# The first feed-forward unit of a two-block kernel: the norm's inverse root multiplied in PSUM behind the up projection

### What is the reference?

```python
def _rms(x, w, eps=1e-6):
    y = x * lax.rsqrt(jnp.mean(x * x, axis=-1, keepdims=True) + eps)
    return y * w
...
# h: 256 tokens and 2 ahead of them, 1024 channels; FF = 2816
u = _rms(h, norm_ffn_w) @ w_up                 # 1024 -> 2 * 2816
u = _causal_dwconv(u, ffn_dw_w, ffn_dw_b)      # 3 taps over tokens
h = h + (silu(u[..., :FF]) * u[..., FF:]) @ w_down
```

### What does the change do?

The input of the first up projection becomes the residual times the norm's weight, without the inverse root, and its parts are made tile by tile behind the residual add. The sum of squares is made by products with ones (`norm_sum_of_two`, inside `split_raw`), ScalarE takes one root over all tokens, and VectorE one reciprocal. Every tile of the up projection is multiplied by it in place in PSUM, on VectorE, and ScalarE's first tap waits for that. The order of VectorE's work in a group is new. On GpSimd two additions of squares are put behind a weight half.

```diff
 # TensorE
-            token_sum_of_two(TQ, "ffn1")
-            inverse_spread(4, TQ)
             def ffn(up, down, width, count):
-                if up == "up1":
-                    split_chunk(up, 0, 0, width, first=INPUTS["ffn1"] * KB)
-                else:
-                    split_raw(up, "ffn2", x_high, x_low, width)
+                raw_high = ffn_high if up == "up1" else x_high
+                split_raw(up, "ffn" + up[-1], raw_high, x_low, width)
 # ScalarE
-            squares_of_sum("mix_out1", lambda t: res[:, t, Q0:T1], "up1")
-            token_roots(slice(0, 3), col("eps6"))
-            x_high_parts(x_high, sq, TQ, NORMS["ffn1"] * KB)
+            squares_of_sum("mix_out1", lambda t: res[:, t, Q0:T1], "up1", ffn_high, "norm_ffn_w")
+            root_of_mean(4, TQ, D, "eps6", root[:, 0:TQ], rooted)
...
-                        sc.wait_ge(tile_done, STREAM.done(phase, i, t))
+                        sc.wait_ge(scaled, n.next(scaled))
                         act_fn(taps[:, 4 * (g % 2) + e, :], ps[:, bk, 0:SEQ], ACT.Identity, tap0,
 # VectorE
-            add_tiles("mix_out1", lambda t: res[:, t, Q0:T1], TQ, "up1")
-            token_inverses(2, 3)
-            norm(TQ, lambda k: res[:, k, Q0:T1], lambda k: sq[:, k, 0:TQ], "norm_ffn_w", ps[:, 4, P:])
-            x_low_parts(x_low, sq, x_high, TQ, "ffn1")
+            add_tiles("mix_out1", lambda t: res[:, t, Q0:T1], TQ, "up1", ffn_high, x_low, "norm_ffn_w", "ffn1")
+            inverse_root(TQ, 2)
...
+                def scale(e):
+                    t, b, _ = tile_at(e)
+                    ve.wait_ge(tile_done, STREAM.done(phase, i, t))
+                    ve.tensor_tensor(ps[:, b, 0:TQ], ps[:, b, 0:TQ], rinv[:, 0:TQ], ALU.mult).then_inc(scaled, 1)
...
-                for e in range(4):                 # per tile: taps 1 and 2; for e >= 2 the gated product;
-                    ...                            # behind tiles 1 and 3 a weight half
+                scale(0)
+                convolve(0)
+                scale(1)
+                convolve(1)
+                scale(2)
+                behind(phase, i, tile_at(1)[0] // 2, "up1")
+                convolve(2)
+                scale(3)
+                gated(2)
+                convolve(3)
+                gated(3)
+                behind(phase, i, tile_at(3)[0] // 2, "up1")
 # GpSimd
-                if up == "up1":
-                    add_squares("ffn1", 5, 7, width)
-                    low_g(up, 0, 0)
-                else:
-                    low_g(up, 0, 0)
-                    add_squares("ffn2", 5, 7, width)
+                low_g(up, 0, 0)
+                add_squares("ffn" + up[-1], 5, 7, width)
                 low_g(up, 0, 1)
```

More of the change, by code:

```diff
@@ L42 @@
 LOG_MIN = 2.0 ** -63
-NORMS = {"mix1": 0, "mem": 1, "ffn1": 2, "mix2": 3, "out": 4}
+NORMS = {"mix1": 0, "mem": 1, "mix2": 2, "out": 3}
 CW = 2 * P
@@ L166 @@
 BODY[('scalar', 'heads1')] = {'bank_full4': 4, 'max_ready': 4, 'probs_ready': 4, 'bank_full6': 4, 'bank_full7': 4}
-BODY[('scalar', 'up1')] = {'act_ready0': 2, 'tap0': 8, 'gate_act': 4, 'act_ready1': 2}
+BODY[('scalar', 'up1')] = {'scaled': 8, 'act_ready0': 2, 'tap0': 8, 'gate_act': 4, 'act_ready1': 2}
 BODY[('scalar', 'up2')] = {'gate_act': 4}
@@ L269, in blocks_kernel @@
         mixed_high = rounded("mixed_high", [P, KB, TQ], "act")
+        ffn_high = rounded("ffn_high", [P, KB, TQ], "conv")
         ya_high = rounded("ya_high", [P, KB, SEQ], "branch", 2 * KB * TQ)
@@ L380, in blocks_kernel @@
         consts_ready = sem("consts_ready")
-        squared, rooted, normed = sem("squared"), sem("rooted"), sem("normed")
+        squared, rooted, normed, scaled = sem("squared"), sem("rooted"), sem("normed"), sem("scaled")
         token_rooted, token_inverse, inverse_ready = sem("token_rooted"), sem("token_inverse"), sem("inverse_ready")
@@ L818, in _ @@
                 split_chunk("mix_out1", 0, c, TQ, x_high=mixed_high, x_low=x_high)
-            token_sum_of_two(TQ, "ffn1")
-            inverse_spread(4, TQ)
             def ffn(up, down, width, count):
-                if up == "up1":
-                    split_chunk(up, 0, 0, width, first=INPUTS["ffn1"] * KB)
-                else:
-                    split_raw(up, "ffn2", x_high, x_low, width)
+                raw_high = ffn_high if up == "up1" else x_high
+                split_raw(up, "ffn" + up[-1], raw_high, x_low, width)
                 for c in range(1, 4):
-                    split_chunk(up, 0, c, width)
+                    split_chunk(up, 0, c, width, x_high=raw_high)
                 with pe.Fori(1, 5) as i:
                     for c in range(4):
-                        split_chunk(up, i, c, width)
+                        split_chunk(up, i, c, width, x_high=raw_high)
                 for c in range(2):
-                    split_chunk(up + "_end", 0, c, width)
+                    split_chunk(up + "_end", 0, c, width, x_high=raw_high)
                 def chunk(phase, i, c, first, last):
@@ L1311, in squares_of_sum @@
                         if raw is not None:
-                            sc.activation(raw[:, t, 0:SEQ], src(t), ACT.Copy, scale=col(weight, t)).then_inc(x_high_ready, 1)
+                            sc.activation(raw[:, t, 0:src(t).shape[-1]], src(t), ACT.Copy, scale=col(weight, t))\
+                              .then_inc(x_high_ready, 1)
             def tables2():
@@ L1841, in low_raw @@
                     ve.wait_ge(x_high_ready, INPUTS[which] * KB + t + 1)
-                    ve.scalar_tensor_tensor(low[:, t, 0:SEQ], dst(t), col(weight, t), raw[:, t, 0:SEQ].bitcast(F32),
+                    ve.scalar_tensor_tensor(low[:, t, 0:width], dst(t), col(weight, t), raw[:, t, 0:width].bitcast(F32),
                                             ALU.mult, ALU.subtract).then_inc(x_low_ready, 1)
@@ L1928, in group1, with tile_at, convolve @@
             def group1(phase, i, j, g):
-                for e in range(4):
+                def tile_at(e):
                     t = 4 * (g % 2) * (phase == "up1") + e
+                    return t, STREAM.bank(phase, t), taps[:, 4 * (g % 2) + e, :]
+                def scale(e):
+                    t, b, _ = tile_at(e)
+                    ve.wait_ge(tile_done, STREAM.done(phase, i, t))
+                    ve.tensor_tensor(ps[:, b, 0:TQ], ps[:, b, 0:TQ], rinv[:, 0:TQ], ALU.mult).then_inc(scaled, 1)
+                def convolve(e):
+                    t, b, acc = tile_at(e)
                     w = j + e if e < 2 else j + (FT + e - 2)
-                    b = STREAM.bank(phase, t)
-                    acc = taps[:, 4 * (g % 2) + e, :]
                     def tap(k):
@@ L1943, in group1, with gated @@
                       .then_inc(tile_read[b], 1)
[L1944 to L1950, removed]
+                def gated(e):
+                    t, b, acc = tile_at(e)
+                    ve.wait_ge(tile_read[b], STREAM.before(phase, i, t) + 1)
+                    ve.wait_ge(gate_act, n.next(gate_act))
+                    ve.tensor_tensor(branch[:, j + (e - 2), 0:SEQ], silu_g[:, 2 * (g % 2) + e - 2, :], acc, ALU.mult)\
+                      .then_inc(act_ready[g % 2], 1)
+                scale(0)
[10 more added lines that the diff above has]
+                behind(phase, i, tile_at(3)[0] // 2, "up1")
             with ve.Fori(0, 5) as i:
@@ L1968, in _ @@
             add_down("down1", lambda b: res[:, 2 * b:2 * b + 2, META:T1])
-            token_inverses(4, 4)
+            token_inverses(3, 4)
             norm(SEQ, lambda k: res[:, k, META:T1], lambda k: og[:, k, :], "norm_mix_g_2", ps[:, 4, P:])
@@ L2202, in _ @@
             add_tiles("mix_out2", lambda t: res2[:, t, :], SEQ, "cross_q", cross_high, cross_low, "norm_x_g_2", "cross")
-            inverse_root(SEQ, 2)
+            inverse_root(SEQ, 3)
             n.next(bank_full[4], 3)
@@ L2237, in _ @@
             add_tiles("cross_out", lambda t: res2[:, t, :], SEQ, "up2", x_high, x_low, "norm_ffn_g_2", "ffn2")
-            inverse_root(SEQ, 3)
+            inverse_root(SEQ, 4)
             def group2(phase, i, j, g):
@@ L2266, in _ @@
             add_down("down2", lambda b: res2[:, 2 * b:2 * b + 2, :])
-            token_inverses(5, 2)
+            token_inverses(4, 2)
             norm(SEQ, lambda k: res2[:, k, :], lambda k: xT[:, k, 0:SEQ], "final_norm_g_2", ps[:, 4, P:])
```

### What does the profiler show before the change?

The page is one execution under the profiler, slowest core; times in us unless marked ns, Lnnn a source line. Parts: engine busy times, 40 slices in busy tenths (PEclk is TensorE's granted clock), DMA queues, the critical chain, the costliest instruction groups (busy, mean ns, idle before and its releaser), DMA issues.

```text
span 1183.8 us, 24898 instructions
## 1 busy us (share of the span) xinstructions
PE 1142.3 (96%) x8962; PEld 1095.9 (93%) x8962; DVE 738.6 (62%) x1362; ACT 601.5 (51%) x1120; POOL 654.3 (55%) x455
## 2 busy tenths in 40 slices
PE   6999999999989999999899999999989999999997
PEld 6999999998889999999899999898979989999996
DVE  5675756688857777427775757576697546444322
ACT  5644444445346565337645454555535455444332
POOL 4666666660356666545654636373665436656642
PEclk9999999999989999999999999999989999999998
DMA  8443444442344545543433334233435435555541
GB/s 324 146 143 142 157 141 162 142 148 72 143 178 145 192 168 194 189 148 138 143 143 127 126 116 162 101 113 142 179 107 179 143 107 179 182 179 206 179 143 36
DMA packets 26209, 179.43 MB, mean 152 GB/s; under 512 B 2848, under 2 KB 4128, under 8 KB 4768
## 3 DMA queue, kind: packets, MB, share of 16 engines
q1 hardware_dynamic: 25856, 178.28, 42.0%
q10 hardware_dynamic: 288, 0.27, 0.1%
HBM read 177.49 MB, written 1.05 MB: 151 GB/s over the span
## 4 chain that ended last, share of the span: by engine, by line
PE 74%; DVE 11%; issue 7%; POOL 4%; ACT 2%; DVEq 0%; DMA 0%; POOLq 0%; ACTq 0%
PE ps L567 51%; PE ps L845 10%; POOL parts L417 2%; PE ps L923 2%; PE ps L662 1%; DVE act L1806 1%; DVE work L2166 1%; PE ps L633 1%; PE ps L607 1%; ACT parts L1116 1%; DVE branch L1947 1%; PE ps L916 1%; POOL res L2379 1%; DVE work L1713 1%; PE ps L690 1%
## 5 line engine op out<-in xcount | busy, mean ns | idle before, releaser
L417 POOL TENSOR_TENSOR parts<-ring,parts 128x1024 fp32r<-128x1024 f32 x208 | 513.8, 2481 | 470.7 <-ACT parts L1116 467.7
L567 PE MATMUL ps<-x_high,parts 128*128 128x256 f32 (+2 forms) x3088 | 417.6, 284 | 3.4 <-DVE glu L1982 2.0
L567 PEld LDWEIGHTS ps<-x_high,parts 128*128 128x128 f32 x3088 | 387.1, 189 | 14.4 <-issue 8.1
L1116 ACT ACTIVATE parts<-ring 128x1024 fp32r<-128x1024 f32 x324 | 323.9, 1049 | 136.9 <-PE ps L845 69.3
L417 DVE TENSOR_TENSOR parts<-ring,parts 128x1024 fp32r<-128x1024 f32 x116 | 151.8, 1308 | 127.3 <-ACT parts L1116 127.3
L567 PE MATMUL ps<-x_low,parts 128*128 128x256 f32 (+2 forms) x1520 | 214.5, 284 | 0.0
L567 PEld LDWEIGHTS ps<-x_low,parts 128*128 128x128 f32 x1520 | 196.3, 189 | 0.0
L1733 DVE SCALAR_TENSOR_TENSOR ps<-glu,table_sb,ps 128x256 f32<-128x256 f32 x232 | 93.3, 480 | 0.6 <-DVE ps L1733 0.2
L845 PE MATMUL ps<-act_high,parts 128*128 128x256 f32 x704 | 87.8, 279 | 0.0
L845 PEld LDWEIGHTS ps<-act_high,parts 128*128 128x128 f32 x704 | 85.1, 188 | 0.0
L567 PE MATMUL ps<-parts,x_high 128*128 128x256 f32 x448 | 62.3, 285 | 0.9 <-DVE work L2081 0.9
(11 more groups left out here) (330 smaller groups left out, 1660.3 us busy)
## 6 DMA issues: line engine op xcount, KB each, us to landing
ring<-weights SPq DMA_DIRECT2D x166, 1024.0 KB, 4.8
res<-h_in SPq DMA_DIRECT2D x4, 272.0 KB, 3.6
act<-mem SPq DMA_DIRECT2D x1, 1024.0 KB, 14.8
out<-xT SPq DMA_DIRECT2D x4, 256.0 KB, 2.5
table_sb<-table SPq DMA_DIRECT2D x1, 969.5 KB, 9.1
table_sb<-table ACTq DMA_DIRECT2D x1, 132.5 KB, 3.4
work<-positions ACTq DMA_DIRECT2D x1, 128.0 KB, 4.4
```

The source lines that it names most:

```text
L417: eng.tensor_tensor(parts[:, LOW - HIGH + p, cols], ring[:, slot, cols], parts[:, p, cols].bitcast(F32), ALU.subtract)\
L567: mm = pe.matmul(out, left(k), right(k), start=step_ == 0 and k == 0, stop=step_ == 2 and k == KB - 1)
L1116: sc.activation(parts[:, p, cols], ring[:, slot, cols], ACT.Copy).then_inc(split_high, 1)
```

### What were the times without the change?

| | |
|---|---|
| median of 3 runs | 1185.38 us (1184.91 to 1185.74) |
| the profiled execution, its own time | 1185.46 us |
| its span in the trace | 1183.8 us |
| mean granted TensorE clock | 0.987 |
| busy: PE (TensorE) / DVE (VectorE) / ACT (ScalarE) / POOL (GpSimd) | 1142.3 / 738.6 / 601.5 / 654.3 us |
| chain that ended last: PE / DVE / issue / POOL / ACT | 74% / 11% / 7% / 4% / 2% |
| out projection ends, first product of the up projection, first product of the down projection | 338.1, 344.1, 475.1 us |

### Faster or slower?

Slower: a run takes 0.88% more time than it did.

The changed kernel takes 1195.3 us (median of 5 runs, 1194.9 to 1199.5) against 1185.4 us (median of 5 runs too, 1184.9 to 1188.2): ratio 1.0088, with a 95% interval of 1.0076 to 1.0099, so it is slower by 0.9%. The profiled execution took 1195.3 us, with a span of 1193.7 us.

The account below looks back on a forecast made before the run. TensorE's wait was taken to bound the start, VectorE's longer group the loop. A loop loss of 23 us, less 5 absorbed and 6.5 gained ahead, made about +11 us: 1196 us, between 1184 and 1209.

Parts of the forecast that it names:

- both sides of the sum: Whole kernel: loop loss of 23 us on one side, 5 us absorbed and 6.5 us gained on the other.
- later work would absorb 5 us: Behind the loop's groups: the PSUM banks' lead and the following projection absorb about 5 of the 23 us lost.
- The gain ahead of the loop: Before the second up chunk: taking the norm off TensorE's path gives about 6.5 us back.
- The group: Up projection loop, four tiles: VectorE needs 13.3 to 14.8 us, about 14.0, against 11.7 of TensorE.
- The multiplies: VectorE, each group: four added PSUM multiplies of about 0.43 us, 1.7 us in all.
- The waits for the first tap: VectorE, each group: two tiles have nothing between multiply and ScalarE's 0.56 us tap, adding about 1.3 us of waits.
- The gated products: VectorE, each group: 3.1 us spent on gated products, 1.55 us each on the mean.
- the way to the other side: Loop: gated products shrink, a group stays near 12 us, loop loses 3 us, time 1182 us; faster by over 0.2%: 0.13.
- The loop's loss: Up projection loop: ten groups at about 14.0 us lose 23 us before anything is absorbed.

### Why the prediction came out as it did

The change moves the first feed-forward norm behind the up projection, and it was forecast to be 11 us slower, at 1196 us. It is 9.9 us slower, at 1195.3 us. The direction and the mechanism, a VectorE group longer than TensorE's, were right. But sizes were off on both sides of the sum, one step, that later work would absorb 5 us, failed, and that the total still came out is in part luck.

**The main cause.** VectorE works in a fixed order, and the multiply puts ScalarE into the middle of it: multiply, ScalarE's first tap, VectorE's other two taps. With nothing in between, VectorE stands still for 0.98 us behind each of the first two multiplies of a group, and a group of four tiles takes 13.18 us where TensorE needs 11.7. ScalarE too works in a fixed order, and makes the weight parts behind the SiLU of those tiles, so TensorE gets its weights late: over eight groups it stood still for 8.0 us by its products and 11.1 us by its weight loads, all of it for weight parts (before: 0.7 and 1.5 us). With those two multiplies merely put in a row, and no instruction added or removed, a group took 11.78 us and the kernel 1182.7 us, 12.6 us less. With the multiplies kept in number and length but with nothing waiting for them, the kernel took 1184.8 us. So it is the order of the round trips far more than the added work: of the 14.7 us that the multiplies cost in all (without them the kernel took 1180.6 us), the new place of one multiply gives back 12.6 with all the work still there. The traces agree: from the second up chunk to the first down product the changed kernel takes 138.9 us, with the two multiplies in a row 124.7, without multiplies 123.6. How much the work costs by itself is known only roughly, 2 us by the first run and 4 by the second (in which the gated products also changed their length).

**The gain ahead of the loop: 6.5 us forecast, 5.1 measured.** The second weight chunk of the up projection starts at 346.49 us, before at 351.59. The mechanism is the one forecast: TensorE no longer waits for sum, root, reciprocal and normalised input. From the end of the out projection to that chunk it takes 6.6 us (339.87 to 346.49) instead of 13.5, so 6.9 us are saved there. (Part of the 13.5 was the clock: before, the granted clock, a mean of its two levels (1.2 and 2.4 GHz), was 0.68 over 338 to 346 us and 0.86 over 346 to 352; in the changed kernel it is 1.00 in both.)

But the out projection itself ends 1.8 us later (338.11 to 339.87), and it begins only 0.1 us later (312.37 to 312.47). The forecast left out that the moved work lands in a stage that has its own deadline: ScalarE now makes raw input parts, 0.50 us each, beside the squares that it already made there, and two of them stand ahead of the weight parts of the third chunk. From its first product to that chunk the out projection takes 14.2 us instead of 13.5, 0.8 us more by the unrounded times. The runs bear this out: it is 14.2 in every trace with raw parts, and 13.5 in the one of the kernel that takes the norm in full ahead and has only the loop's multiplies. The rest, 0.9 us, is the clock behind that chunk's wait: 0.72 over 326 to 332 us, against 1.00 before. It did not fall in every trace with raw parts: with the two multiplies in a row the same wait was 2.44 us, the clock stayed at 1.00, and these 0.9 us were not lost. The length of the wait, 2.46 us where it was 0.15, says less than it seems: with the norm ahead and no raw parts it was 1.68 us, as TensorE came to it earlier there too. Rows of the changed kernel, and last the one of that run:

```profile
324.18 0.49 ACT L1309 ACTIVATE ffn_high<-res,table_sb 128x258 fp32r<-128x258 f32 x1
324.58 1.99 ACT L1113 ACTIVATE parts<-ring 128x1024 fp32r<-128x1024 f32 x2
326.71 1.20 PE L568 MATMUL ps<-mixed_high,parts 128*128 128x258 f32 x8 [2.46 <-ACT parts L1113]
...
326.04 1.20 PE L567 MATMUL ps<-mixed_high,parts 128*128 128x258 f32 x8 [1.68 <-ACT parts L1116]
```

**The group: 14.0 us forecast (13.3 to 14.8), 13.18 measured.** The multiplies were right (1.7 us forecast; 13.6 us over eight groups measured). The waits for the first tap were too short in the forecast: 1.3 us for two of them, against 2 times 0.98, as the hand-over from VectorE to ScalarE and back adds about 0.4 us to the tap's 0.56. The gated products were too long: they were carried over at 1.55 us each, and took 0.64 us in the changed kernel, 1.8 us less in a group. (With the multiplies left out and the new order kept they took 1.56 us, so what counts is where they fall beside GpSimd's work.) The forecast named shorter gated products as the way to the other side. It came true in this part, but the waits did not fold into each other, and the group did not get near 12 us.

**What absorbs the loss: 5 us forecast, nothing measured.** Here a step failed. The loss was put at 23 us for ten groups, less 5 that the lead of four PSUM banks and the down projection were to take up; no row stood behind the 5. Ten groups at 1.43 us over before (13.18 - 11.75) are 14.3 us, and the stretch from the second up chunk to the first down product, ten and a half groups, lost more than that, 15.5. Between the first and the second group TensorE waited 1.87 us for weight parts, and its granted clock over 352 to 360 us, again a mean of its two levels, was 0.79, after 1.00 over the six microseconds ahead. The down projection and all behind it took 708.3 us against 708.8, a difference smaller than that between traces of kernels that are alike there (707.8 to 710.8). The lead of the banks did not help, because, as the profile lists it, TensorE does not wait for banks: all its waits in that stretch, 11.0 us, are for weight parts, 7.7 for ScalarE's and 3.3 for GpSimd's, and a group that is late delays the parts of the next.

The clock behind the first group, windows view of the changed kernel (stretch: length, busy us of TensorE, weight loads, VectorE, ScalarE, GpSimd with counts, granted clock, DMA share, GB/s):

```profile
346.00:352.00 6.00, 6.00 (x52) 6.00 (x51) 3.46 (x8) 1.86 (x6) 0.98 (x1) 1.00 0.49 175
352.00:360.00 8.00, 6.13 (x38) 5.95 (x37) 5.78 (x10) 5.08 (x7) 3.38 (x2) 0.79 0.25 80
```

So the total was met in part by luck. The loop's loss was taken too high (23 us against 15.5), the 5 us to be absorbed hid most of that (18 net), and the gain ahead of the loop was taken too high as well (6.5 against 5.1).

### What carries over to other kernels?

Work that is moved off one engine's wait and behind another's product is paid for in the order of the engine that gets it. Write out that engine's group with each wait at its place, and compare its length with the time of the bounding engine; busy shares (VectorE was busy for 70.3 of 105.5 us, 67%, when its order set the pace together with ScalarE's) don't show it. Where a step goes to another engine and back, put the next tile's step in the gap: two multiplies in a row gave back 12.6 us here, and turned the change into a gain of 0.3% over before.

### What did the runs show of the hardware?

The same two-input operation on VectorE changes its length with where its inputs lie and what GpSimd does. A multiply of 258 columns with one input and its output in PSUM took 0.42 to 0.44 us in every run that has it; with inputs and output in SBUF it took 0.80 us on the mean in the loop (0.42 to 1.46 over the run), and the gated products, both inputs in SBUF, took 0.41 to 2.48 us. In the kernel before, a gated product that starts during GpSimd's weight half ends 0.28 us behind it (384.76 + 1.85 against 383.94 + 2.39); timeline of both engines:

```profile
383.94 2.39 POOL L417 TENSOR_TENSOR parts<-ring,parts 128x1024 fp32r<-128x1024 f32 x1 [0.72 <-ACT parts L1116]
384.76 1.85 DVE L1947 TENSOR_TENSOR branch<-work 128x256 f32 x1 [0.23 <-DVE work L1942]
```

In the changed kernel the gated product comes first and takes 0.43 us, VectorE's weight half follows, and GpSimd's half, started 0.12 us later, takes 3.37 us, about 1 us longer than before:

```profile
385.03 0.43 DVE L1951 TENSOR_TENSOR branch<-work 128x256 f32 x1 [0.23 <-DVE work L1944]
385.37 1.22 DVE L418 TENSOR_TENSOR parts<-ring,parts 128x1024 fp32r<-128x1024 f32 x1
385.49 3.37 POOL L418 TENSOR_TENSOR parts<-ring,parts 128x1024 fp32r<-128x1024 f32 x1 [2.30 <-ACT parts L1113]
```

The Trainium skill, page "SBUF — State Buffer", section "SBUF: two separate sides", says that VectorE operations with two SBUF inputs and GpSimd operations that read SBUF share a pair of ports, that the one which starts first holds it for the whole instruction, and that the other is blocked. These rows agree: whichever started first kept its short length, and the other was lengthened by about what was left of it.
